# A fused encoder block on 8 cores: attention tiles paced by a weight for each unit, w_down units in three pieces, some passes given to the engine planned to end first

## What was changed

Attention tiles are no longer spread evenly over the units between two positions: each kind of unit has a weight, and a tile waits for the unit at which its share of the weight is reached. For the last group the stretch ends 8 units ahead of its bound and not 4. A w_down unit is issued as three operations of 8 matmuls, each waiting for its own 8 of the 24 input chunks. Copies out of PSUM (q, k, v) were given to ScalarE and VectorE in turn, and go now to the one that the planner's model has ending first; squares and additions of some norms choose in the same way between GpSimd and ScalarE or VectorE, with 2 us in GpSimd's favour. The lru chains of the last group get a higher priority, and the additions of the last final norm go to VectorE.

```diff
-        flip = [0]
+        def sooner(*ops, slack=0.0):
+
+            end = lambda k: S_.start_of(ops[k][1], ops[k][4], ops[k][5]) + ops[k][2] - (slack if k == len(ops) - 1 else 0)
+            return ops[min(range(len(ops)), key=end)]
 
         def copy_op(out, in_, reads, writes, cols=G, scale=1.0):
-            flip[0] ^= 1
-            if flip[0]:
-                return o_act(cols, lambda e: e.activation(out=out, in_=in_, func=AF.Copy, scale=scale), reads, writes)
+            a_ = o_act(cols, lambda e: e.activation(out=out, in_=in_, func=AF.Copy, scale=scale), reads, writes)
...
+            return sooner(a_, d_)
...
         def square_add(src, b_src, key, i, st_, on_act, add_dve=False):
...
+            a_ = o_act(G, lambda e: e.activation(out=tN[:, sq, :], in_=src, func=AF.Square), [b_src], [b_N[sq]])
+            p_ = o_pool(G, lambda e: e.tensor_tensor(out=tN[:, sq, :], in0=src, in1=src, op=ALU.mult), [b_src], [b_N[sq]])
+            yield a_ if on_act else sooner(a_, p_, slack=SLACK)
...
-                o_ = o_dve if add_dve else o_pool
...
+                d_, p_ = (o_(G, fn, [b_N[acc], b_N[sq]], [b_N[acc]]) for o_ in (o_dve, o_pool))
+                yield d_ if add_dve else sooner(d_, p_, slack=SLACK)
...
-        def mmd(bank, r):
+        def mmd(bank, r, part):
             def f(e):
-                for kk in range(24):
+                for kk in range(8 * part, 8 * part + 8):
...
-            return o_pe(t_pe(G, 24), f, b_rv(r) + b_aT, [b_ps[bank]])
+            return o_pe(t_pe(G, 8), f, b_rv(r) + b_aT[8 * part:8 * part + 8], [b_ps[bank]])
...
-            yield go(lru(g, c, xc), P_BG if g else P_SMALL)
+            yield go(lru(g, c, xc), P_SMALL if g == 0 else P_EV if g + 1 == ngrp else P_BG)
...
-            yield from square_add(xs, b_x[s_][k], (kind, f), d, st_, True)
+            yield from square_add(xs, b_x[s_][k], (kind, f), d, st_, True, kind == "down" and f == ngrp - 1)
...
-                elif kind == "down" and k == 0:
-                    for fc in range(24):
-                        yield need(("val", g, fc))
...
-                    yield mmd(bank, r)
+                    for part in range(3):
+                        for fc in range(8 * part, 8 * part + 8):
+                            yield need(("val", g, fc))
+                        yield mmd(bank, r, part)
...
+        WEIGHT = {"upg": 0.2, "val": 1.4, "wout": 1.1, "down": 4.6, "lrux": 0.3, "gate": 0.3, "q": 1.0, "k": 1.0,
+                  "v": 1.0}
+        weight = [0.0]
+        for kind, g, i in units:
+            weight.append(weight[-1] + WEIGHT[kind])
+
+        def pacer(p0, p1):
+
+            def pace(x):
+                w = weight[p0] + x * (weight[p1] - weight[p0])
+                p = p0
+                while p < p1 and weight[p + 1] <= w:
+                    p += 1
+                return p
+            return pace
...
-            p1 = max(p0 + 1, p1 - 4)
+            p1 = max(p0 + 1, p1 - (4 if g + 1 < ngrp else 8))
...
-            fl.go(attention(g, (lambda x, p0=p0, p1=p1: int(p0 + x * (p1 - p0))) if g else None), P_T)
+            fl.go(attention(g, pacer(p0, p1) if g else None), P_T)
```

More of the change, by code:

```diff
@@ L22 @@
 KVS = 4
+SLACK = 2.0
 TW = 516
@@ L542, in build @@
         P_T, P_SMALL, P_EV, P_D, P_BG = 0, 1, 2, 3, 5
-        flip = [0]
+        def sooner(*ops, slack=0.0):
+            end = lambda k: S_.start_of(ops[k][1], ops[k][4], ops[k][5]) + ops[k][2] - (slack if k == len(ops) - 1 else 0)
+            return ops[min(range(len(ops)), key=end)]
         def copy_op(out, in_, reads, writes, cols=G, scale=1.0):
-            flip[0] ^= 1
-            if flip[0]:
-                return o_act(cols, lambda e: e.activation(out=out, in_=in_, func=AF.Copy, scale=scale), reads, writes)
+            a_ = o_act(cols, lambda e: e.activation(out=out, in_=in_, func=AF.Copy, scale=scale), reads, writes)
             if scale == 1.0:
-                return o_dve(cols, lambda e: e.tensor_copy(out=out, in_=in_), reads, writes)
-            return o_dve(cols, lambda e: e.tensor_scalar(out=out, in0=in_, scalar1=scale, scalar2=None, op0=ALU.mult),
-                         reads, writes)
+                d_ = o_dve(cols, lambda e: e.tensor_copy(out=out, in_=in_), reads, writes)
+            else:
+                d_ = o_dve(cols, lambda e: e.tensor_scalar(out=out, in0=in_, scalar1=scale, scalar2=None, op0=ALU.mult),
+                           reads, writes)
+            return sooner(a_, d_)
         def first_of(g):
@@ L592, in square_add @@
                 acc = st_["acc"]
-                o_ = o_dve if add_dve else o_pool
-                yield o_(G, lambda e: e.tensor_tensor(out=tN[:, acc, :], in0=tN[:, acc, :], in1=tN[:, sq, :],
-                                                      op=ALU.add),
-                         [b_N[acc], b_N[sq]], [b_N[acc]])
+                fn = lambda e: e.tensor_tensor(out=tN[:, acc, :], in0=tN[:, acc, :], in1=tN[:, sq, :], op=ALU.add)
+                d_, p_ = (o_(G, fn, [b_N[acc], b_N[sq]], [b_N[acc]]) for o_ in (o_dve, o_pool))
+                yield d_ if add_dve else sooner(d_, p_, slack=SLACK)
                 yield put("N", sq)
@@ L760, in fin_q @@
                 yield need(("tq", g - 1, h))
-            flip[0] ^= 1
-            use_act = flip[0]
             for c in range(2):
                 lo, hi = c * 64, c * 64 + 64
[L765 to L773, removed]
+                yield copy_op(qz[lo:hi, h, c, :], banks[bank][lo:hi, :], [b_ps[bank]], [b_q[h]], G, 0.125)
             yield put("bank", bk)
```

## The computation

```python
h = rms_norm(x, norm1_g)
lru_x, lru_gate, q, k, v = split(h @ w_in)          # 5 x 512 columns
lru_h = rg_lru(causal_dwconv(lru_x), ...)            # gates, then a scan over positions
out_a = gelu(lru_gate) * lru_h
out_b = diff_attention(q, k, v, ...)                 # 4 heads, two softmax maps each, 64-wide
x = x + concat(out_a, out_b) @ w_out
h = rms_norm(x, norm2_g)
gate, val = split(h @ ffn_w_up)                      # 2 x 3072 columns
x = x + (gelu(causal_dwconv(gate)) * val) @ ffn_w_down
return rms_norm(x, final_norm_g)
```

## The kernel as it stood

| | before |
|---|---|
| median of 3 runs | 1922.72 us (1920.48 to 1955.96) |
| profiled execution, its own time | 1922.08 us |
| span of the slowest core in it | 1920.5 us (cores: 1907.8 to 1920.5) |
| TensorE (PE) busy | 1729.9 us, 90% |
| VectorE (DVE) busy | 1131.1 us, 59% |
| ScalarE (ACT) busy | 1074.2 us, 56% |
| GpSimd (POOL) busy | 573.2 us, 30% |
| exponentials of attention, ScalarE | x640, 532 ns each |
| evacuation of an upg unit, ScalarE | x192, 605 ns and 787 ns |
| 128x512 squares, ScalarE | x152, 628 ns |
| 128x512 norm additions, GpSimd | x161, 1277 ns |
| chain that ended last | PE 79%, DVE 6%, issue 5%, ACT 5%, DMA 3% |

### Its profile

One profiled execution on the slowest core, in us unless ns is written; L12 is line 12 of the kernel. 1 busy time (PEld: TensorE's weight loads), 2 busy tenths in 40 slices (PEclk: granted clock), 3 DMA queues, 4 the chain that ended last, 5 costly groups with the idle time before them and its releaser, 6 DMA issues.

```text
span 1920.5 us, 32126 instructions; the slowest of 8 cores (1907.8 to 1920.5 us)
## 1 busy us (share of the span) xinstructions
PE 1729.9 (90%) x9458; PEld 838.3 (44%) x9458; DVE 1131.1 (59%) x2136; ACT 1074.2 (56%) x1877; POOL 573.2 (30%) x808
## 2 busy tenths in 40 slices
PE   5766897699999989999999999999999998998996
PEld 2332443244454444444444444444444554543442
DVE  4874878237772458635883388615784267623741
ACT  3373676237872478823781378535784467931731
POOL 3443346232521215203430335122521312212201
PEclk9886999799999999999999999999999999998998
DMA  9765687684344325344535453543534333342542
GB/s 289 242 183 150 200 279 231 158 222 175 136 154 143 106 104 176 134 141 143 199 131 170 141 175 130 175 138 127 198 110 155 126 117 121 117 169 99 177 145 95
DMA packets 54825, 306.44 MB, mean 160 GB/s; under 512 B 5760, under 2 KB 5888, under 8 KB 31232
## 3 DMA queue, kind: packets, MB, share of 16 engines
q1 hardware_dynamic: 51456, 298.10, 46.2%
q0 software_dynamic: 3200, 6.29, 2.2%
HBM read 267.66 MB, written 42.99 MB: 162 GB/s over the span
## 4 chain that ended last, share of the span: by engine, by line
PE 79%; DVE 6%; issue 5%; ACT 5%; DMA 3%; POOL 1%; SPq 0%; DVEq 0%; ACTq 0%; POOLq 0%
PE pb L727 39%; PE pb L751 17%; PE pb L743 6%; PE pb L1013 6%; PE pb L1047 5%; PE pb L1277 2%; DMA xp<-wa 2%; PE pb L735 2%; ACT aT L824 1%; PE pb L562 1%; ACT PT L1035 1%; DMA xp<-x 1%; DVE pb L1032 1%; DVE ob L1089 1%; ACT tG L932 1%
## 5 line engine op out<-in xcount | busy, mean ns | idle before, releaser
L727 PE MATMUL pb<-H,ring 128*128 128x512 bf16 x3784 | 880.3, 384 | 49.1 <-ACT tL L843 22.6
L727 PEld LDWEIGHTS pb<-H,ring 128*128 128x128 bf16 x3784 | 362.2, 99 | 471.6 <-issue 95.2
L1035 ACT ACTIVATE PT<-pb 128x512 bf16<-128x512 f32 (+3 forms) x640 | 316.2, 532 | 316.3 <-PE pb L1013 200.8
L594 POOL TENSOR_TENSOR tN<-tN 128x512 f32<-128x512 f32 x161 | 205.5, 1277 | 536.7 <-ACT tN L583 532.6
L751 PE MATMUL pb<-aT,ring 128*128 128x512 bf16 x1536 | 340.5, 379 | 0.9 <-DVE aT L949 0.9
L962 DVE TENSOR_TENSOR xp<-pb,xp 128x512 f32<-128x512 f32 x128 | 88.4, 691 | 354.0 <-PE pb L751 236.2
L751 PEld LDWEIGHTS pb<-aT,ring 128*128 128x128 bf16 x1536 | 149.0, 98 | 177.6 <-issue 5.4
L1013 PE MATMUL pb<-qz,KT 128*128 128x512 bf16 (+3 forms) x640 | 191.4, 350 | 29.2 <-ACT PT L1035 23.9
L1047 PE MATMUL pb<-Va,PT 128*128 128x129 bf16 x2176 | 192.9, 222 | 19.0 <-DVE tO L1083 13.3
L583 ACT ACTIVATE tN<-xp 128x512 f32<-128x512 f32 x152 | 94.5, 628 | 189.3 <-DVE xp L962 171.2
L949 DVE TENSOR_TENSOR aT<-pb,aT 128x512 bf16<-128x512 f32 x192 | 130.8, 685 | 118.0 <-PE pb L727 98.1
(11 more groups left out here) (94 smaller groups left out, 1507.5 us busy)
## 6 DMA issues: line engine op xcount, KB each, us to landing
ring<-wa SPq DMA_DIRECT2D x128, 1024.0 KB, 4.9
ring<-wd SPq DMA_DIRECT2D x56, 768.0 KB, 4.2
xp<-wa SPq DMA_DIRECT2D x36, 1024.0 KB, 8.4
xp<-x SPq DMA_DIRECT2D x68, 512.0 KB, 8.3
wa<-ring SPq DMA_DIRECT2D x17, 1024.0 KB, 11.5
out<-xp SPq DMA_DIRECT2D x32, 512.0 KB, 5.2
ring<-wd POOLq DMA_DIRECT2D x8, 768.0 KB, 11.8
wd<-ring SPq DMA_DIRECT2D x8, 768.0 KB, 8.2
```

The lines of the kernel that those rows point to most:

```text
L594: yield o_(G, lambda e: e.tensor_tensor(out=tN[:, acc, :], in0=tN[:, acc, :], in1=tN[:, sq, :], op=ALU.add), [b_N[acc], b_N[sq]], [b_N[acc]])
L727: last = e.matmul(banks[bank][:], lhsT=rv(r)[:, kk * 512 + c * 128:kk * 512 + (c + 1) * 128], rhs=hd[0][:, kk, :], start=(kk == 0), stop=( ...
L1035: yield o_act(N, lambda e: e.activation(out=PT[:, p, 0:N], in_=banks[bank][:, 0:N], func=AF.Exp), [b_ps[bank]], [b_PT[p]], "exp")
```

## Expected

The prediction took TensorE to set the time where the change acts. Its gains, 12 + 8 + 2 + 0.5 = 22.5 us with 0 for the pieces, gave 1900 us, with a range of 1872 to 1924 us.

## Timing with the edit

The edit saved 0.81% of the run time.

The changed kernel takes 1905.5 us (median of 4 runs, 1905.2 at best) where the kernel before took 1921.6 us (4 runs) in the same comparison. The ratio is 0.9919, with a 95% interval of 0.9897 to 0.9942: faster by 0.8%. The profiled execution spans 1903.6 us on its slowest core, against 1920.5 before.

The account below looks back on a forecast made before the run.

Parts of the forecast that it names:

- The term for moving tiles out of the upg units: 400 to 1720 us: tiles moved into w_down and val units shorten exponential and upg evacuation waits; gain 12 us.
- The term for the last group: Around the last w_out: attention ending four units earlier wins back idle time and lower clock; gain 8 us.
- The term for the pieces: w_down units: issuing each in three pieces adds only waits that are mostly met; 0 us.
- The opening: First 400 us: bound by loads and by norm chains that keep their engines; gain 2 us.
- The end: End of the kernel: one addition ahead of a 3.3 us wait goes from GpSimd to VectorE; gain 0.5 us.
- The way to the other side: w_down units: denser attention outruns three buffers, ScalarE queues; 15 us of new waits plus lower clock, giving 1930 us.

## Review

### Why the prediction was right in its number and wrong in its parts

The forecast was 1900 us, by a sum of 22.5 us of gains; the chip took 1905.5, a gain of 16, and the range held it. The direction was right, and most parts were not: the largest gain forecast (12 us from moving attention tiles) came out as a loss, and a part that was put at nothing (the pieces) gave most of the gain. That the number held is in part luck.

**The main cause.** The gain comes from the handover to the last w_out. Before, 20.4 us passed between the w_down unit ahead of it and w_out, filled only with attention tiles that waited for exponentials and with a wait for the last head, and the 64 matmuls of w_out then ran 16.1 us at a granted clock of 0.86 and not 13.8 at 1.00. The parts that remove it, without the weights and without the choice of engines (w_down in three pieces, an earlier end of the last attention, the higher priority of the last group's lru chains, the last norm's additions on VectorE), took the kernel to 1898.7 us, ratio 0.9885. The stage ahead of the last w_out fell from 229.7 to 215.2 us there with nearly the same matmuls (1286 and 1274), the last stage from 183.1 to 178.5, and the rest stayed (394.8 to 393.0, 1112.9 to 1113.4). In the whole change these two stages gain 22.9 us and the opening 8.9, and the middle gives back 14.9. The other two parts of the change work against each other: with the weights added the ratio is 1.0001, with the choice of engines on top it is 0.9919. That is about -22, +22 and -16 us.

**The term for moving tiles out of the upg units (12 us of gain): wrong in sign.** The step that failed is that moving tiles into w_down and val units shortens the waits for exponentials and for the upg evacuation. The first did shorten, from 13.3 to 4.1 us, but the second grew from 5.2 to 22.6 us, and the stage from the second to the seventh w_out went from 1112.9 to 1127.8 us on the slowest core (1112.9 to 1120.8 on the median one of the eight). With the change as it is but even pacing, that stage took 1107.9 us; without the choice of engines the weights took it from 1113.4 to 1132.2 us. Why is seen in the timeline of the kernel after, all engines, near 1400 us:

```profile
1393.78 5.50 PE L728 MATMUL pb<-H,ring 128*128 128x512 bf16 x24
...
1394.29 5.39 DVE L604 SCALAR_TENSOR_TENSOR H<-xp,prm,tN 128x512 bf16<-128x512 f32 x8
...
1401.96 1.45 ACT L923 ACTIVATE tG<-pb,prm 128x512 f32<-128x512 f32 x2 [1.79 <-DVE aT L930]
...
1402.88 2.94 PE L728 MATMUL pb<-H,ring 128*128 128x512 bf16 x8 [3.60 <-ACT tG L923]
```

VectorE scales the next norm in eight passes (5.39 us), the upg passes behind them stand still, ScalarE waits for their buffers, and TensorE, which has issued three units in a row (24 matmuls, 5.50 us) and filled the three banks, waits 3.60 us. Then the unit itself takes 2.94 us where others take 1.89, since the clock has fallen (0.83 from 1400 to 1410 us). A like wait stands at 510 us (3.59 us). With even pacing and all else of the change, the same norm is scaled in one piece as well, but two attention tiles stand between one unit and the next (VectorE and TensorE):

```profile
1381.26 5.38 DVE L604 SCALAR_TENSOR_TENSOR H<-xp,prm,tN 128x512 bf16<-128x512 f32 x8
...
1385.40 0.59 PE L1004 MATMUL pb<-qz,KT 128*128 128x512 bf16 x2
1385.83 0.62 PE L1038 MATMUL pb<-Va,PT 128*128 128x129 bf16 x8
1386.29 1.89 PE L728 MATMUL pb<-H,ring 128*128 128x512 bf16 x8
```

A unit starts every 2.6 us there and not every 1.7, and TensorE does not wait at all from 1380 to 1400 us, at a granted clock of 1.00. Tiles in an upg stretch are cover for TensorE, not only load on ScalarE; of the 640 tiles the weights left 153 there of 272. The prediction counted ScalarE's passes and did not ask what TensorE would do when VectorE was taken.

**The term for the last group (8 us): right in mechanism, too small, and set on the wrong part.** It named the idle time and low clock around the last w_out, and that is where the gain is. The stage ahead of the last w_out lost 18.0 us, of which about 8 is attention moved to earlier stages (91 matmuls fewer), and the last stage 4.9 us. The wait of 6.7 us is gone; of the 6 us that it put down to the lower clock, 2.3 are seen in w_out. But it gave the effect to the four units' earlier end. With the pieces and this earlier end the kernel took 1910.5 us (one execution), with the pieces alone 1910.0. Whether the earlier end is needed beside the raised priority was not tried.

**The term for the pieces (0 us): wrong.** The step that failed is that three pieces of a w_down unit add only waits. The pieces alone took the kernel to ratio 0.9929 (0.9896 to 0.9962), about 14 us, of which 9.4 are seen ahead of the last w_out, for they make room for attention: before, two tiles fitted between two whole units of 5.2 us. Half of that tail then turned into another wait, 9.3 us for the last lru chain, and it is the raised priority of that chain, with the additions moved to VectorE at the end, that frees it: 1898.7 against 1910.5 us. The pieces give most of the gain by themselves, but it can be had without them. With everything else in place and w_down units whole again the kernel took 1897.5 us (ratio 0.9868), less than the change. The gain is spread there, against before: 8.3 us in the opening, 6.8 up to the seventh w_out, 5.5 up to the last, 1.1 behind it. The wait for the last head is back (6.9 us), but 220 tiles stay in the upg stretches, and the stage from the second to the seventh w_out takes 1106.1 us. So the handover is where this change gains, and not the only place where one can.

**The opening (2 us): too small.** Up to the second w_out the slowest core gained 8.9 us, the median core 6.4, with 69 more matmuls in it on the slowest. The prediction took the norm chains to keep their engines there; in fact 3 of the 8 squares of the norm near 320 us went to ScalarE. The choice of engines matters for it: on the median core this stage took 390.3 us before, 391.6 with the choice undone, 387.1 with the choice and even pacing, 383.9 with the whole change.

**The end (0.5 us): right.** The last wait went from 3.3 to 2.5 us with the addition on VectorE. The rest of the last stage's gain is w_out at full clock, 2.3 us, which belongs to the handover, and some 2 us not traced.

**The way to the other side** named in the forecast (queues at the exponentials in the w_down units, 15 us) did not come: that wait fell. The new waits and the lower clock came in the upg units instead: 17.4 us more behind the upg evacuation.

**What stays open.** Beside the weights the choice of engines gives 16 us; beside even pacing the ratios cannot tell (0.9863 with an interval of 0.0058 either way, against 0.9885), and one profile each puts the median core at 1887.8 us with it and 1896.4 without. The norm half carries it: with squares and additions fixed and copies still choosing the kernel took 1.0072 times before, with the copies in turn and the norms choosing 0.9915. Of the 16 us, 12 lie between the fourth and the fifth w_out (212.2 us on the median core without the choice, 199.7 with it), where 5 of the 11 squares that changed engine lie in one norm. That a shorter norm is what helps, and not an order that happens to suit, was not shown: before has all eight of these squares on GpSimd and takes 201.6 us there. Nor were the lru priority and the last additions told apart; the 9.3 us wait that vanished speaks for the first.

The Trainium skill, "Perfetto Trace Analysis", section "Identifying the Most-Contended Engine", says that a matmul busy share is a poor measure of the distance to the peak, because matmuls are pipelined. No run here tests that reason. That the share misleads is seen here for another one: the 64 matmuls of the last w_out count as 16.1 us busy before and 13.8 after, at a granted clock of 0.86 and of 1.00.

### What to carry to other kernels

Where a long list of dense units hides latency-bound work, look at its last handover first: what is left over when the dense units run out stands fully exposed, and one handover was worth more here than all that was won in 1100 us of steady work. When filler work is placed by what another engine has free, count also what the bound engine needs it for: units with heavy evacuation need filler as cover. And when parts of a change are tuned together, undo each one alone in the end: here the kernel was faster with the w_down units whole again (0.9868 against 0.9919), and it seems so with even pacing too (0.9863, in two executions).

### What was not expected of the hardware and of the schedule

A wait of some 3 us costs more than itself. The kernel after has eight waits of TensorE of 2.7 to 3.6 us between 400 and 1720 us, and the granted clock of the 10 us around each is 0.66 to 0.83. Behind the 3.60 us wait at 1402.9 us a unit of 8 matmuls took 2.94 us, not 1.89. Behind the 9.3 us gap ahead of the last w_out with the pieces alone the clock was 0.86 over 16 us:

```profile
1725.00:1741.00 16.00, 15.93 (x64) 6.85 (x65) 4.84 (x7) 4.24 (x7) 6.34 (x5) 0.86 0.17 50
```

And a statically planned order is sensitive: between 1905 and 1935 us (norms free to choose, and fixed) lie only 11 squares on another engine and what the planner made of them, and 25 of these 30 us lie between two w_outs.
